# Two convolution tiles of a hybrid decoder step, moved behind VectorE's copies of index sums

**Profile.** How to read it: one execution, slowest core, us unless ns; L and a number is a source line. 1 busy time by engine, 2 the same in 40 slices (tenths; PEclk the granted TensorE clock), 3 DMA queues, 4 the chain that set the end, 5 groups by cost and what they waited for, 6 DMA issues and landing times.

```text
span 2244.8 us, 37909 instructions
## 1 busy us (share of the span) xinstructions
PE 2129.0 (95%) x14968; PEld 1849.8 (82%) x14968; DVE 1366.6 (61%) x2194; ACT 802.5 (36%) x1155; POOL 241.4 (11%) x412
## 2 busy tenths in 40 slices
PE   7999989789999999999999999888899999999998
PEld 7999986334688799999999999853357878999998
DVE  6665568784442656665666655878754425576645
ACT  4334534233220334333543344341332204353333
POOL 1000003444100000000010000144340000000000
PEclk9999999999997999999999999989999969999999
DMA  6445534466401344545445455335562013444452
GB/s 260 171 167 188 178 116 134 118 181 209 150 20 41 113 169 147 172 159 180 152 163 191 169 185 166 129 111 151 176 207 112 20 41 131 159 170 164 168 186 78
DMA packets 118307, 331.29 MB, mean 148 GB/s; under 512 B 18225, under 2 KB 75698, under 8 KB 88050
## 3 DMA queue, kind: packets, MB, share of 16 engines
q1 hardware_dynamic: 97314, 282.11, 36.7%
q0 software_dynamic: 17248, 41.69, 6.2%
q10 hardware_dynamic: 3568, 5.07, 0.6%
HBM read 323.73 MB, written 5.07 MB: 146 GB/s over the span
## 4 chain that ended last, share of the span: by engine, by line
PE 76%; DVE 14%; SPq 4%; ACT 3%; issue 2%; DMA 1%; ACTq 0%; DVEq 0%
PE bank L536 75%; SPq L434 3%; DVE ring_r L1779 2%; ACT arena_r L1319 2%; PE bank L539 1%; SPq L398 1%; DVE tmp L1898 1%; DVE arena L2206 1%; DVE arena L1987 1%; DVE arena L1977 1%; DVE m L1985 1%; DVE rstd L1810 1%; DVE stat L2011 0%; DVE arena L2009 0%; DVE arena L2024 0%
## 5 line engine op out<-in xcount | busy, mean ns | idle before, releaser
L536 PE MATMUL bank<-arena_r 128*128 128x288 f32 x3920 | 972.5, 297 | 2.9 <-DVE h_r L1784 1.3
L536 PE MATMUL bank<-arena_r,ring_r 128*128 128x288 f32 x2928 | 865.2, 295 | 0.0
L536 PEld LDWEIGHTS bank<-arena_r 128*128 128x128 f32 x3920 | 684.5, 189 | 8.6 <-DVE h_r L1784 5.1
L1779 DVE TENSOR_TENSOR ring_r<-ring,arena_r 128x2048 fp32r<-128x2048 f32 x214 | 485.0, 2287 | 231.9 <-ACT arena_r L1319 231.2
L536 PEld LDWEIGHTS bank<-arena_r,ring_r 128*128 128x128 f32 x2928 | 551.5, 188 | 0.0
L1319 ACT ACTIVATE arena_r<-ring 128x2048 fp32r<-128x2048 f32 x214 | 406.8, 1908 | 281.2 <-PE bank L536 268.3
L536 PE MATMUL bank<-h_r,arena_r 128*128 128x288 f32 (+1 forms) x1296 | 385.6, 298 | 0.0
L536 PE MATMUL bank<-arena 128*128 128x128 f32 (+12 forms) x2288 | 274.5, 313 | 41.9 <-DVE arena L2003 14.4
L536 PEld LDWEIGHTS bank<-arena 128*128 128x128 f32 (+7 forms) x2288 | 205.8, 181 | 99.8 <-issue 42.1
L536 PE MATMUL bank<-tmp_r,arena_r 128*128 128x288 f32 x896 | 265.0, 296 | 0.0
L536 PEld LDWEIGHTS bank<-h_r,arena_r 128*128 128x128 f32 (+1 forms) x1296 | 245.5, 189 | 1.0
(11 more groups left out here) (311 smaller groups left out, 2080.5 us busy)
## 6 DMA issues: line engine op xcount, KB each, us to landing
ring<-in_w SPq DMA_DIRECT2D x230, 1024.0 KB, 4.9
ring<-in_v SPq DMA_DIRECT2D x128, 128.0 KB, 3.0
ring<-in_v POOLq DMA_DIRECT2D x128, 128.0 KB, 3.2
ring<-in_k POOLq DMA_DIRECT2D x80, 128.0 KB, 3.5
ring<-in_k SPq DMA_DIRECT2D x80, 128.0 KB, 3.6
arena<-in_k SPq DMA_DIRECT2D x48, 128.0 KB, 3.7
arena<-in_k POOLq DMA_DIRECT2D x48, 128.0 KB, 3.6
arena<-in_ki POOLq DMA_DIRECT2D x80, 32.0 KB, 2.1
```

What stands on the lines that cost most here:

```text
L536: state["last"] = nc.tensor.matmul(out, lhsT, rhs, start=start, stop=stop, skip_group_check=True)
L1779: tt(as_r(w_), w_, as_r(slab_r[:, m_ % ROUNDED, :]).bitcast(F32), ALU.subtract).then_inc(*ve.up("dve_step"))
```

**Timings so far.**

| | us |
|---|---|
| median of 3 runs | 2246.31 (2243.41 to 2248.09) |
| profiled execution, its own time | 2246.43 |
| its span | 2244.8 |
| TensorE matmul busy | 2129.0 (95%) |
| VectorE busy | 1366.6 (61%) |
| ScalarE busy | 802.5 (36%) |
| copies of index sums (L2003), 8 | 0.69 each |

**Computes.**

```python
def shortconv_mixer(u, conv0, w_conv):
    bg, cg, xin = jnp.split(u, [B_DIM, 2 * B_DIM], axis=-1)
    z = cg * xin
    zp = jnp.concatenate([conv0.astype(z.dtype), z], axis=1)
    y = zp[:, 0:T] * w_conv[0]
    for j in range(1, CONV_W):                      # CONV_W = 3
        y = y + zp[:, j:j + T] * w_conv[j]
    return bg * y, zp[:, -(CONV_W - 1):]

def index_scores(qi, wi, ki):                        # sample: 2052 keys, the 256 largest are kept
    s = jnp.einsum('bthd,bsd->bths', qi, ki) * (IDX_DIM ** -0.5)
    return jnp.einsum('bths,bth->bts', jax.nn.relu(s), wi * (IDX_HEADS ** -0.5))

def sparse_attend(q, k_sel, v_sel, valid):           # prompt: two blocks of 128 queries
    s = jnp.einsum('bqgrd,bqkgd->bqgrk', qg, k_sel) * (HEAD_DIM ** -0.5)
    p = jax.nn.softmax(jnp.where(valid[:, :, None, None, :], s, -jnp.inf), axis=-1)
    return jnp.einsum('bqgrk,bqkgd->bqgrd', p, v_sel).reshape(B, Tq, C_DIM)
```

**Modification.** Tile 2 of the convolution stood inside the softmax of block 0, between the second and the third pair of heads that are normalized; it now stands behind `index_in(1)`, between the two softmaxes. `index_in(2)` stood behind tile 3; it now stands in front of it. The operations and their operands are the same, TensorE's and ScalarE's orders too.

```diff
                     for c4 in range(4):
                         if c4 % 2 == 0:
                             eng.wait_ge(*ve.after("prompt_exp", 4))
-                        if c4 == 2 and i == 0:
-                            conv(2)
                         nc.vector.reciprocal(...)
...
                 index_in(0)
                 prompt_softmax(0)
                 index_in(1)
+                conv(2)
                 prompt_softmax(1)
+                index_in(2)
                 conv(3)
                 ve.mark("conv_done")
-                index_in(2)
                 prompt_out(0)
                 index_in(3)
                 prompt_out(1)
```

**Forecast.** VectorE was taken to set the pace, with TensorE idling behind it. Gains of 2.07 and 3.1 us, stated as 5.15 us a layer, give 10.3 us for two layers: 2246.3 - 10.3 = 2236.0 us, in 8 of 10 cases 2232.0 to 2240.5.

**After the run.** New time over old: 0.9961, so close to no change.

In nine runs of each kernel the median went from 2244.81 us to 2235.75 us. The ratio is 0.9961 with a 95% interval of 0.9951 to 0.9971, which is 8.75 us less (6.5 to 11.0: (1 - ratio) x 2244.81); the two medians themselves differ by 9.06 us. The nine executions of the kernel before lie 7.2 us apart, and the profiled execution after (2232.26 us, span 2230.6 us) is the lowest of its nine.

The account below looks back on a forecast made before the run.

Parts of the forecast that it names:

- The tile behind the third copy: Third index copy: without tile 3 ahead it frees TensorE's bank sooner; tile hides in the 6.49 us wait; gain 3.1 us.
- The tile in the softmax: Block 0's softmax: without tile 2, block 1's scores come by about 398.5, VectorE is ready at 399.5; gain 2.07 us.
- the late output copies hold TensorE: Tile 3 before output copies freeing four banks: if TensorE stood through the whole tile, 3.1 us a layer would return.
- both layers' gains reach the end: Stage's end on TensorE releases key loads and VectorE's long search, which move as a whole; two layers gain 10.3 us.
- its worst case: TensorE held by late output copies, plus low clock through some matmul work behind costing a few us more: 2250 us.

**Why the prediction was right.**

**The main cause.** The whole change measured 8.75 us less (ratio 0.9961, interval 0.9951 to 0.9971), and most of it comes from one move: VectorE now reads the third index sum out of its PSUM bank before it computes tile 3 of the convolution, not after. With that move alone the kernel took 2238.02 us against 2243.28, ratio 0.9972 or 6.3 us. TensorE works in order and its next product needed that bank; its wait fell from 6.67 to 3.69 us in layer 0, and the stretch from block 1's softmax to the copy from 12.6 to some 9.6 us in both layers. Tile 2 of the convolution moved alone, from inside the softmax of block 0 to behind the second index copy, gave ratio 0.999 or 2.2 us (0.2 to 4.3); its own stretch became 2 us shorter in each layer.

**The tile behind the third copy (tile 3, 3.1 us a layer): right.** The prediction had the copy come sooner by the tile's whole length and the tile vanish in the wait in front of the fourth copy. Measured: 2.92 and 2.99 us. With the tile left out altogether that wait grew from 3.32 to 6.43 us and the stretch kept its 8.03 us, so the tile costs nothing in its new place. (The prediction's two gains, 2.07 and 3.1 us, add up to 5.17 us a layer and not to the 5.15 that it states; for two layers both give 10.3 us.)

**The tile in the softmax (tile 2, 2.07 us a layer): the size right, the way to it wrong in one step.** Measured: 1.85 and 2.04 us. The prediction said that without the tile the scores of block 1 would be there 3.1 us sooner, at about 398.5 us, 1 us before VectorE is ready. They are there some 4.3 us sooner (3.1 + 1.2), 2.2 us before VectorE is ready. In its old place the tile left TensorE idle for 3.26 us, and the granted clock behind that was 0.50, which is 1.2 GHz; the last two transposes then took 0.69 us and the first scores 2.02 us. In the new order the clock in those windows is 1.00, which is 2.4 GHz, and with the tile left out the same work took 0.44 and 1.07 us and VectorE waited for the scores only 0.87 us. So 1.2 of the 2.07 us were a wait that the tile had made for itself. The sum did not suffer, because VectorE, not TensorE, decides when the softmax starts in both reckonings; that the wrong arrival time cost nothing is luck. Whoever had estimated what remains of the tile's cost from the old wait would have said 1.0 us, and it is 2.2 us. The Trainium skill, "TensorE: Matmul & The Clock Gate", section "What's actually happening", has the array's clock at 1.2 GHz by default and after idling, and at 2.4 GHz after sustained work; the granted clocks of 0.50 and 1.00 here agree.

**That the late output copies hold TensorE: rightly given little.** TensorE has 3.57 us of transposes that need none of these banks. With tile 3 moved behind the output copies the kernel took 2236.08 us, ratio 0.996 against 0.9961, and the stretch that would have shrunk, from the third to the fourth index copy, did not.

**That both layers' gains reach the end: right within what the times can tell.** The forecast was 10.3 us and 2236.0 us; the median was 2235.75 us, and the interval of the gain, 6.5 to 11.0 us, holds the forecast 10.3. The first stage's gain came through whole: between the two stages the profiles before and after differ by 0.1 us, and the first key load, which TensorE's last product of the stage releases, came at 419.07 us instead of 425.64, 5.1 us of it from the stage and 1.5 us from an earlier start. The nearness of the two medians is partly luck: the prediction started from 2246.3 us, and more runs of the kernel before gave 2244.81.

**What it did not foresee.** The stretch between the third and the fourth index copy was counted as unchanged. In the profiled pair it was 0.32 and 1.26 us shorter, so the two stages together lost 11.4 us and not 9.8. Eight more lengths of this stretch, two from each kernel of the experiments, range from 8.02 to 9.31 us. They go with the clock at the end of TensorE's wait for the third index copy: 8.02 to 8.04 us in the five layers where it stood at 1.00, and 8.35 to 9.31 us in the seven where it stood at 0.50.

The clock had fallen in two places. Where the copy stood behind tile 3, TensorE waited 5.3 to 6.7 us and the clock stood at 0.50 at the end of all four waits. And where tile 2 stood between the two softmaxes, TensorE waited 1.2 and 2.1 us for the softmax of block 1, and the clock fell there in five of seven layers; with the tile in its old place or left out it fell there in none of five. So the early copy seems to shorten this stretch by up to 1.3 us a layer, and the new place of tile 2 seems to take that back in many of them; with six profiled executions this is argued and not shown. The change cannot be credited with this part in every run. The profile of the kernel after has the clock at 1.00 in both layers and is the fastest of its nine executions, by 2.5 us; whether the other eight had the longer stretch stays open, since they have no trace. The prediction had a low clock through some of the matmul work behind only as part of its worst case. In the five layers that have both moves and both tiles it occurred three times, at about 1 us each, which leaves this stretch (9.09 to 9.17 us) about as long as in the kernel before (8.35 and 9.30 us).

**What to carry to other kernels.**

When an in-order engine reads results from a small rotation of banks, put each read of a bank in front of work that nobody waits for; look for the longest wait of the producer and at the one instruction that ended it, here a copy of 0.69 us behind 3.1 us of other work. The Trainium skill, "PSUM — Partial Sum Buffer", section "PSUM bank collisions raise a hardware error", asks for a semaphore guard by bank and 32-partition quadrant, in its simple version by bank. The guard of this kernel is by bank, and the trace shows what it can cost: it passes the reader's order on to TensorE, which stood for 6.67 us with transposes behind it that needed no bank of VectorE. Price a filler by the wait that is left when the filler is gone, and not by the wait seen while it delays the producer: the one seen was 2.07 us, the one left 0.87 us. And where a move lets the producer run ahead, look at what it then waits for: with waits of 1.2 and 2.1 us that the new place of tile 2 opened for TensorE, its clock fell in five layers of seven.

**What the runs showed of the hardware.**

A tile of 3.1 us on VectorE lengthened its stretch by 4.17 us: it took 13.52 us with the tile in its old place (layer 1) and 9.35 us without it, since TensorE came out of a 3.26 us wait at the 1.2 GHz level and ran its next transposes and scores in 0.69 and 2.02 instead of 0.44 and 1.07 us. Behind the wait for the third index copy the clock's state was not the same each time: in layer 0 of the kernel after, the first four matmuls behind it (3.68 us of idling) took 0.44 us, and the clock fell to 0.50 only in the transposes that follow; in the kernel without the tiles in layer 1, whose layer 0 has the same order, they took 0.69 us behind 3.03 us of idling, at a clock that had been 0.50 since 406 us. There it fell behind a wait of 2.06 us, with 2.03 us of matmuls and a wait of 1.16 us before that; the kernel after had a wait of 2.15 us in the same place and kept 1.00. Such a place thus varies by about 1 us (8.03 against 9.09) with nothing changed in it.
